# Attention scores on all 128 rows, x loads on other queues, and a new order on VectorE in a hybrid decoder layer

### Which function is being tuned?

```python
hn = _rmsnorm(x, mix_norm_w[layer])
proj = hn @ w_in[layer]
aq, ak, av, ag, hq, hf, hi, hg = jnp.split(proj, split_at, axis=-1)
aq, ak = _partial_rotary(aq, positions), _partial_rotary(ak, positions)
attn = _longnet_mixture(aq, ak, av)   # windows (128,1), (512,4), (2048,16): (window, dilation)
rec = _hgrn2_chunked(silu(hq), 1 - f, hi, log(f))   # f = lb + (1-lb)*sigmoid(hf), chunks of 64
y_attn = _head_rmsnorm(attn, ...) * silu(ag)
y_hgrn = _head_rmsnorm(rec, ...) * silu(hg)
x = x + jnp.concatenate([y_attn, y_hgrn], axis=-1) @ w_out[layer]
return _rmsnorm(x, final_norm_w)
```

### What was edited?

- Query tiles get a plane for each head: plane 0 holds the first head's 64 rows and zeros in the other 64, plane 1 the reverse. Both heads' score matmuls now read all 128 rows of the keys. The zeros are written once into each tile, by VectorE at the end of the first stage and by GpSimd at the start of the second; loads write only a head's own rows, in two transfers in place of one.
- The second block of x is loaded by GpSimd's queue, between the weights av and G, and the later blocks by ScalarE's, behind the eviction of each transposed piece. Before, all were on SP's queue. GpSimd's first weight load now waits for the third x tile and the others have no such wait.
- VectorE's order in a block of the first stage is changed; the first values of attention are asked for later in ScalarE's order.
- To make room, the final norm's weights share the tile of the staged output weights (wso), and their load waits until those are used.

```diff
@@ -179,7 +179,8 @@
 
         def stretch_tiles(i):
             kTb[i] = sb(f"kTb{i}", [128, S], BF16)
-            qTb[i] = sb(f"qTb{i}", [128, S // 2], BF16)
+
+            qTb[i] = sb(f"qTb{i}", [128, 2, S // 2], BF16)
             V4[i] = sb(f"V4_{i}", [128, 4, 5, 192], BF16)
             V1[i] = sb(f"V1_{i}", [128, 17, 192], BF16)
 
@@ -206,12 +207,11 @@
         yT = sb("yT", [128, 4, S], BF16)
         WO = sb("WO", [128, 8, 1024], BF16)
         wso = sb("wso", [128, 1024], F32)
-        fnw = sb("fnw_sb", [128, D], F32)
+        fnw = wso
         yhl = [sb(f"yhl{i}", [128, 4, 512], BF16) for i in range(2)]
         ssc = sb("ssc", [128, 2], F32)
         lnrc = sb("lnrc", [128, 2], F32)
         rstdc = sb("rstdc", [128, 2], F32)
-        junkc = sb("junkc", [128, 1024], BF16)
         psc = [ps(f"psc{i}", [128, 2, 512], F32) for i in range(2)]
         pO = [ps(f"pO{i}", [128, 2, 512], F32) for i in range(2)]
         bs.close()
@@ -353,10 +356,10 @@
             e.dma_start(out=tp[6], in_=cst_d[:, C_IDENT:C_IDENT + 256]).then_inc(s_itr, 16)
             for j in H4:
                 e.dma_start(out=xt[j][:], in_=x_v[0][:, j, :]).then_inc(s_xt[j], 16)
+            e.dma_start(out=mnw[:], in_=mnw_d).then_inc(s_mnw, 16)
             e.dma_start(out=tpi, in_=pos_d).then_inc(s_pos, 16)
             e.dma_start(out=RST[:], in_=cst_d[:, C_RST:C_RST + 512]).then_inc(s_rst, 16)
 
-            e.dma_start(out=mnw[:], in_=mnw_d).then_inc(s_mnw, 16)
             for k, t in enumerate((cosc, sinc)):
                 e.wait_ge(s_sin, k + 1)
                 e.dma_start(out=cs_d[k].rearrange("f (g i) -> g f i", g=16), in_=t).then_inc(s_cso, 16)
@@ -375,10 +378,6 @@
                     e.wait_ge(s_RO, 2 * st + k + 1)
                     e.dma_start(out=rot_v[:, 8 * k:8 * k + 8, tsl], in_=t[:]).then_inc(s_roo, 16)
 
-            e.wait_ge(s_W["ak"], 32)
-            for j in H4:
-                e.wait_ge(s_hn, j + 1)
-                e.dma_start(out=xt[j][:], in_=x_v[1][:, j, :]).then_inc(s_xt[j], 16)
             for st in range(NST):
                 tsl = slice(st * 512, (st + 1) * 512)
                 if st:
@@ -416,21 +410,10 @@
 
                 if st == NST - 1:
                     rotated_out(st)
-                    for c in H4:
-                        recurrence_out(c)
-                    for c in H4:
-                        gate_out(c)
-                else:
-                    x_rows(0)
-                    x_rows(1)
-                    recurrence_out(0)
-                    recurrence_out(1)
-                    x_rows(2)
-                    recurrence_out(2)
-                    x_rows(3)
-                    recurrence_out(3)
-                    for c in H4:
-                        gate_out(c)
+                for c in H4:
+                    recurrence_out(c)
+                for c in H4:
+                    gate_out(c)
                 if st == 0:
                     load_tables(0)
 
@@ -593,6 +576,9 @@
                 if st >= 2:
                     e.wait_ge(s_pj, 32 * (st - 1))
                 e.activation(out=hnT[st % 2][:, :, j * 128:(j + 1) * 128], in_=ptr[:].rearrange("p (c t) -> p c t", t=128), func=AF.Copy).then_inc(s_hnT, 1)
+                if 1 <= st and st + 1 < NST:
+                    e.wait_ge(s_hn, 4 * st + j + 1)
+                    e.dma_start(out=xt[j][:], in_=x_v[st + 1][:, j, :]).then_inc(s_xt[j], 16)
 
             def proj_of(st, k, u):
                 e.wait_ge(s_pj, gidx(st, k, u) + 1)
@@ -661,7 +647,7 @@
                 load_v4(e, 0)
 
             def first_values():
-                e.wait_ge(s_pj, gidx(NST - 1, "ak", 3) + 1)
+                e.wait_ge(s_pj, gidx(NST - 1, "av", 3) + 1)
                 e.dma_start(out=AM[:], in_=cst_d[:, C_AMASK:C_AMASK + 256]).then_inc(s_AM, 16)
                 load_v16(e, 0)
                 load_v1(e, 0)
@@ -767,6 +751,8 @@
                 values_a(st, 2)
                 square(st, 2)
                 values_a(st, 3)
+                if not more:
+                    first_values()
                 norm(st, 2)
                 square(st, 3)
                 norm(st, 3)
@@ -792,7 +778,10 @@
         def dve_p(e):
             def x_square(st, j):
                 n = 4 * st + j
-                e.wait_ge(s_xt[j], 16 * (st + 1))
+                if st == 1:
+                    e.wait_ge(s_x1[j], 16)
+                else:
+                    e.wait_ge(s_xt[j], 16 * max(st, 1))
                 if n:
                     e.wait_ge(s_ss, n)
                 if st:
@@ -932,17 +921,17 @@
                     for j in H4:
                         x_square(st + 1, j)
                 values(st, 0)
+                sums_of_log(st, 0)
                 values(st, 1)
-                sums_of_log(st, 0)
                 values(st, 2)
+                products(st, 0)
                 sums_of_log(st, 1)
                 values(st, 3)
-                products(st, 0)
                 sums_of_log(st, 2)
                 products(st, 1)
                 masked(st, 0)
+                products(st, 2)
                 sums_of_log(st, 3)
-                products(st, 2)
                 states(st, 0)
                 masked(st, 1)
                 products(st, 3)
@@ -965,6 +954,9 @@
                     x_norm(st + 1, 2)
                     x_norm(st + 1, 3)
             e.wait_ge(s_Y1, 4 * NST)
+            e.wait_ge(s_pj, gidx(NST - 1, "V", 3) + 1)
+            for hh in range(2):
+                e.memset(ap=qTb[0][64 - hh * 64:128 - hh * 64, hh, :], constant=0.0).then_inc(s_qz[0], 1)
             e.nop().then_inc(s_end["dve"], 1)
 
         def pool_p(e):
@@ -1017,12 +1009,13 @@
                 e.tensor_tensor(out=RO2[:], in0=ra, in1=rb, op=ALU.add).then_inc(s_RO, 1)
 
 
-            for n, k in enumerate(KINDS):
+            e.wait_ge(s_xt[2], 16)
+            for k in KINDS:
+                if k == "G":
+                    for j in H4:
+                        e.wait_ge(s_hn, j + 1)
+                        e.dma_start(out=xt[j][:], in_=x_v[1][:, j, :]).then_inc(s_x1[j], 16)
                 for m in range(2):
-                    if (n, m) == (0, 1):
-                        e.wait_ge(s_xt[1], 16)
-                    if n == 1 and m == 0:
-                        e.wait_ge(s_xt[3], 16)
                     e.dma_start(out=W[k][:, 4 * m:4 * m + 4, :], in_=win_v[:, 4 * m:4 * m + 4, WCOL[k]:WCOL[k] + 512]).then_inc(s_W[k], 16)
             for n, (t, val) in enumerate(((stC, 0.0), (attm[0], 0.0), (attm[1], 0.0), (vst[0], 1.0), (vst[1], 1.0))):
                 if n == 4:
@@ -1221,7 +1214,9 @@
             b, c = divmod(s, 4)
             i = s % 2
             e.dma_start(out=kTb[i][:, 0:HB * (b + 1)], in_=qk_d[4 + c][:, 0:HB * (b + 1)]).then_inc(s_kq[i], 16)
-            e.dma_start(out=qTb[i][:], in_=qk_d[c][:, HB * b:HB * (b + 1)]).then_inc(s_kq[i], 16)
+            for hh in range(2):
+                hp = slice(hh * 64, (hh + 1) * 64)
+                e.dma_start(out=qTb[i][hp, hh, :], in_=qk_d[c][hp, HB * b:HB * (b + 1)]).then_inc(s_kq[i], 16)
 
         def load_v16(e, s):
             b, c = divmod(s, 4)
@@ -1277,6 +1272,7 @@
                             e.wait_ge(s_WO, m)
                         e.dma_start(out=wso[:], in_=wout_v[m]).then_inc(s_wso, 16)
                 if s == 4:
+                    e.wait_ge(s_WO, 8)
                     e.dma_start(out=fnw[:], in_=fnw_d).then_inc(s_fnw, 16)
                 gates(4 * s + 2)
                 gates(4 * s + 3)
@@ -1290,15 +1286,15 @@
 
             def scores(g):
                 s = units[g][0]
-                e.wait_ge(s_kq[s % 2], 32 * (s // 2 + 1))
+                e.wait_ge(s_kq[s % 2], 48 * (s // 2 + 1))
+                e.wait_ge(s_qz[s % 2], 2)
                 rg = ring_of_unit[g]
                 if rg >= 2:
                     e.wait_ge(*ring_free[rg - 2])
                 t = psc[rg % 2]
                 for ks, qs, col, w in score_blocks(g):
                     for hh in range(2):
-                        hp = slice(hh * 64, (hh + 1) * 64)
-                        ins = e.matmul(out=t[:, hh, col:col + w], lhsT=kTb[s % 2][hp, ks], rhs=qTb[s % 2][hp, qs], start=True, stop=True)
+                        ins = e.matmul(out=t[:, hh, col:col + w], lhsT=kTb[s % 2][:, ks], rhs=qTb[s % 2][:, hh, qs], start=True, stop=True)
                 ins.then_inc(s_sc, 1)
 
             def values(g):
@@ -1451,6 +1447,9 @@
 
         def pool_b(e):
             e.wait_ge(s_pj, gidx(NST - 1, "av", 3) + 1)
+            stage_wait(e, 1, "pool")
+            for hh in range(2):
+                e.memset(ap=qTb[1][64 - hh * 64:128 - hh * 64, hh, :], constant=0.0).then_inc(s_qz[1], 1)
             se = float(np.sqrt(EPS))
             for n, (half, col, val) in enumerate(((0, 0, 1.0), (64, 0, se), (0, 1, se), (64, 1, 1.0))):
                 if n:
```

(5 more changed lines are left out.)

### What did one profiled run look like?

How to read it: one execution, slowest core, us unless ns; L and a number is a source line. 1 busy time by engine, 2 the same in 40 slices (tenths; PEclk the granted TensorE clock), 3 DMA queues, 4 the chain that set the end, 5 groups by cost and what they waited for, 6 DMA issues and landing times.

```text
span 1045.0 us, 20353 instructions; the slowest of 8 cores (1033.9 to 1045.0 us)
## 1 busy us (share of the span) xinstructions
PE 888.4 (85%) x5792; PEld 469.7 (45%) x5792; DVE 612.5 (59%) x888; ACT 619.8 (59%) x992; POOL 426.9 (41%) x518
## 2 busy tenths in 40 slices
PE   0847989989999899898998877877789989598896
PEld 0323435445454454444544444544455655343342
DVE  3346455476564655655616348567479678565665
ACT  1425556556565674656645577777688888643443
POOL 3114245545346353561534645464364574400000
PEclk9988999999999999999999988887899999899998
DMA  9992533414224143242124475366485460368986
GB/s 186 162 184 74 135 63 104 112 41 157 46 80 131 44 129 75 69 139 46 67 66 107 146 177 137 88 182 145 119 219 147 102 176 22 97 213 297 309 285 260
DMA packets 126651, 139.56 MB, mean 134 GB/s; under 512 B 67152, under 2 KB 108752, under 8 KB 126032
## 3 DMA queue, kind: packets, MB, share of 16 engines
q1 hardware_dynamic: 111424, 126.33, 42.0%
q0 software_dynamic: 8448, 8.39, 5.8%
q10 hardware_dynamic: 6672, 3.54, 1.4%
HBM read 104.42 MB, written 42.21 MB: 140 GB/s over the span
## 4 chain that ended last, share of the span: by engine, by line
PE 53%; DMA 14%; DVE 12%; issue 10%; ACT 8%; SPq 1%; ACTq 1%; POOL 1%; DVEq 1%; POOLq 0%
PE pp L456 23%; PE pp L454 7%; PE pO L1320 6%; PE psc L1301 5%; DMA W_ak<-w_in 3%; ACT P L1348 3%; DVE CUM L847 3%; DMA zt<-x 3%; PE pc L1528 2%; DMA yhl<-yh_scr 2%; PE pc L1530 2%; DMA wso<-w_out 2%; DMA qk_scr<-qst 2%; DVE acc L1406 2%; DVE Mt L855 1%
## 5 line engine op out<-in xcount | busy, mean ns | idle before, releaser
L1348 ACT ACTIVATE P<-psc 128x1024 bf16<-128x1024 f32 (+2 forms) x128 | 114.8, 953 | 23.0 <-PE psc L1301 22.8
L1301 PE MATMUL psc<-qTb,kTb 64*128 64x128 bf16 (+1 forms) x936 | 110.6, 364 | 13.1 <-ACT P L1348 8.0
L1474 POOL TENSOR_SCALAR_AFFINE_SELECT P<-P 128x512 bf16<-128x512 bf16 x128 | 89.2, 699 | 75.6 <-ACT P L1348 75.6
L1320 PE MATMUL pO<-P,V 128*128 128x128 bf16 (+1 forms) x752 | 102.6, 309 | 9.1 <-POOL P L1476 9.0
L992 POOL TENSOR_TENSOR qdec<-QS,E 128x512 bf16<-128x512 f32 x32 | 47.0, 1470 | 139.1 <-ACT E L685 115.7
L984 POOL TENSOR_SCALAR stB<-stS,gt 128x128 bf16<-128x128 f32 x96 | 56.3, 602 | 90.6 <-DVE stS L901 90.6
L1320 PEld LDWEIGHTS pO<-P,V 128*128 128x128 bf16 x752 | 77.0, 128 | 35.0 <-issue 32.4
L839 DVE CAST Vt<-pp 128x512 bf16<-128x512 f32 x32 | 22.0, 687 | 111.3 <-PE pp L454 111.3
L1528 PE MATMUL pc<-WO,yT 128*128 128x512 bf16 x256 | 68.0, 389 | 15.1 <-DMA yhl<-yh_scr 10.4
L1000 POOL TENSOR_TENSOR yh<-Y,SG 128x512 bf16<-128x512 f32 x32 | 50.1, 1582 | 71.9 <-ACT SG L618 66.7
L1476 POOL TENSOR_SCALAR_AFFINE_SELECT P<-P 128x512 bf16<-128x512 bf16 x112 | 75.6, 675 | 0.0
(11 more groups left out here) (138 smaller groups left out, 1834.7 us busy)
## 6 DMA issues: line engine op xcount, KB each, us to landing
xt<-x SPq DMA_DIRECT2D x32, 512.0 KB, 5.6
zt<-x SPq DMA_DIRECT2D x32, 512.0 KB, 9.2
out<-zt SPq DMA_DIRECT2D x32, 512.0 KB, 4.7
V<-v_scr SPq DMA_DIRECT2D x14, 768.0 KB, 8.1
v_scr<-vst SPq DMA_DIRECT2D x32, 192.0 KB, 2.3
qk_scr<-qst SPq DMA_DIRECT2D x32, 128.0 KB, 1.8
qk_scr<-kst SPq DMA_DIRECT2D x32, 128.0 KB, 1.8
yh_scr<-yh SPq DMA_DIRECT2D x32, 128.0 KB, 2.4
```

Of the source, the lines that this page charges most:

```text
L1301: ins = e.matmul(out=t[:, hh, col:col + w], lhsT=kTb[s % 2][hp, ks], rhs=qTb[s % 2][hp, qs], start=True, stop=True)
L1320: ins = e.matmul(out=pO[G % 2][:, hh, oc], lhsT=vb[:, hh * 64:hh * 64 + 128], rhs=prob(gp)[:, hh, col:col + w], start=g in opens and n_ == ...
L1348: e.activation(out=cols_of(prob(g)[:], g), in_=cols_of(psc[ring_of_unit[g] % 2][:], g), func=AF.Exp, scale=0.125).then_inc(s_exp, 1)
L1474: ins = e.affine_select(out=same, in_=same, pattern=[[0, 2], [0, 2], [1, 128]], compare_op=ALU.is_ge, fill=0.0, base=0, channel_multiplier=-1)
```

### How fast was the old version?

| | |
|---|---|
| time, median of 3 | 1047.85 us (1047.84 to 1049.44) |
| the profiled execution, its own time | 1046.57 us |
| its span on the slowest core | 1045.0 us |
| TensorE busy | 888.4 us (85%) |
| VectorE, ScalarE, GpSimd busy | 612.5, 619.8, 426.9 us |
| first stage, second, third | to about 590 us, to about 925 us, to the end |
| score matmuls (L1301) | 936: 504 of 128 columns, 432 of 256 |

### Did it help?

New time over old: 1.0564, so slower.

The changed kernel takes 1108.84 us (median of 4 runs, 1106.27 to 1109.04) against 1047.98 us before: ratio 1.0564, 95% interval 1.0537 to 1.0591. It is slower by 61 us. Some executions on 8 cores run in a slower state, with a lower granted clock on a die; the ratios are taken from the others alone.

The account below looks back on a forecast made before the run. It took transfers to bound the start, TensorE the projections and TensorE's instruction rate attention. From 1048 us it took 9 (start), 7 (projections) and 8 (clock), and added 10 (lost overlap) and 1 (clearing): 1035 us, range 1016 to 1056.

Parts of the forecast that it names:

- The overlap: Attention, dense score matmuls: with all rows used the two heads' overlap is gone, about 240 at some 55 ns more, 13 us.
- The strided ones: Attention, score matmuls with spread queries: taken to be no faster than 128-row matmuls already, so nothing was added for them.
- Its own way to end slower: Attention: granted clock stays and strided scores lose overlap too, 432 wide matmuls by 55 ns, 24 us; chance of slower 0.21.
- 10 of 13 us: Attention: of the 13 us that dense score matmuls lose with the overlap, 10 us were counted on the path.
- The clock: Attention: denser TensorE work should keep more of the high clock level, 8 us taken back, the least certain term.
- The start: Kernel's start: freeing SP's queue lets the 15.21 us query store go when its data is ready, 9 us off, all on path.
- VectorE's order: Projection stage: DVE's new order and the shorter SP queue gain 1 us in each of seven blocks, 7 us in all.
- The clearing of the planes: Writing zeros into the other head's rows of the query tiles: adds 1 us.

### Why was the prediction wrong?

The forecast was 1035 us with a range of 1016 to 1056 us, faster; the kernel took 1108.84 us, where the one before took 1047.98. The main cause is that with all 128 rows the two heads' score matmuls can no longer run beside each other, and most of them cost far more than their columns, since they read every 4th or 16th query: 240 ns in place of 128 for 128 columns. With the score matmuls alone set back to 64 rows the changed kernel took 1047.48 us; with 128 rows alone put into the old kernel it took 1102.36 us.

**The overlap.** The forecast saw it, in the dense scores (queries side by side): 61 ns for 256 columns, where the same matmuls take 114 ns on 128 rows. That was right, and it holds for the others too. Shown by the old kernel with both heads' scores in rows 0 to 63: 113.2 us busy for the 128-column scores, as with 128 rows (112.9 us) and not 61.9 us. The Trainium skill, "TensorE: Matmul & The Clock Gate", Part 3, says that small matmuls placed in different tiles of the array run concurrently. The trace agrees, at 61 against 114 ns.

**The step that failed** is "The strided ones looked no faster than 128-row ones, so I add nothing for them". The comparison was with value matmuls of 128 rows and 128 columns, some 120 ns each, whose moving operand lies side by side. But a score matmul whose queries lie 16 apart takes 240 ns by itself, and only overlap made it 128 ns. The pace of a 64-row matmul was taken for its cost. The yardstick was a slow one, too: those value matmuls write every 4th column of their PSUM tile, and the ones that write side by side took 62 ns (16 from 795.58 to 796.58 us in the trace before); that the writing sets the 120 ns is likely, and no run isolated it. By paces from the timelines the change adds

- 384 matmuls with every 16th query (48 units of 8): 128 to 240 ns, 43 us
- 192 with every 4th query and 256 columns: some 121 ns before, some 228 ns after, 21 us
- 240 dense ones of 256 columns: 61 to 114 ns, 13 us, as forecast

that is 76 us before rounding; the rest of the 84 us by which the scores' busy time grew is in the 120 narrow matmuls and at the edges of groups. The forecast had only the third line. Its own way to end slower, 1057 us, which lay outside its own range, counted the second line with the dense ones' 55 ns and had no first line.

**The share on the path.** 84 us of score time became 60.5 us of attention. TensorE's busy time within attention rose by 75.5 us (248.7 to 324.2 us), as scores also overlap other matmuls, and its idle time there fell by 15 us (53.8 to 38.8 us). The forecast's 10 of 13 us is about the same share, and was right in kind: TensorE was the pacing engine.

**The clock.** The forecast took 8 us back, since denser work should hold the high level. It did not come. Over the whole of attention TensorE was busy 82% before and 89% after, and the grant fell from 0.89 to 0.85 on the slowest core; on all eight cores it was 0.87 to 0.89 before and 0.82 to 0.85 after. What lowered it is not shown. One thing that bears on it is: with the same matmuls in the old kernel, the grant over attention was 0.83 with all 128 rows read by the scores and 0.64 with both heads in rows 0 to 63. Nor would a better clock help the spread reads: sixteen 64-row score matmuls with every 16th query took 2.06 us at a grant of 0.50 and 2.04 us at 1.00, and on 128 rows 3.83 us at 0.50 (784.00 to 787.83 us) and 3.84 us at 0.88 (778.47 to 782.31 us).

**The start.** 9 us were forecast, by freeing SP's queue, so that a store of queries leaves when its data is ready. On one and the same core (core 3, the slowest after) the second block's projections begin at 116.26 us, not 124.02: 7.8 us, nearly the size. But the mechanism has the smaller part of it: 5.1 us are there when the first block's projections begin (27.31 us, not 32.45), ahead of that store, and 2.6 us come after. On the other cores it is 1.8 to 5.8 us and then 0.9 to 4.4 us. The part ahead goes with the first loads of x: half a weight tile no longer runs beside them, since GpSimd now waits for the third x tile, which is the likely cause, though no run isolated it. In that core's chain of waits (start us, us, what), before and after:

```profile
3.38 14.57 DMA xt<-x
```
```profile
2.91 7.98 DMA xt<-x
```

So the nearness of 7.8 to 9 us is in part luck. And most of it was given back on this core; a store was what the forecast had not followed. The waits of the same core between 110 and 530 us, before:

```profile
ACT sgA L625 <- DMA sg_scr<-sgA: 16.3, 6, 3.4
...
POOL yh L1000 <- DMA yh_scr<-yh: 2.8, 8, 0.5
```

and after (us in total, times, longest):

```profile
ACT sgA L611 <- DMA sg_scr<-sgA: 26.5, 6, 5.0
POOL yh L992 <- DMA yh_scr<-yh: 26.0, 13, 3.0
...
PE pp L439 <- ACT sgA L611: 4.3, 6, 1.3
```

A store of the recurrence's result now lands in 3.8 us, not 2.3 (medians of that core; on all eight 3.8 to 4.1 and 2.1 to 2.5); GpSimd waits for the buffer, SP's in-order queue reaches the gates' stores later, ScalarE waits for its gate buffer and TensorE for its PSUM bank. The second, third and fourth block took 69.8, 70.1 and 68.7 us from first projection to first projection, where they took 68.7, 67.5 and 67.8. When the last block begins, 528.81 against 530.40 us, 1.6 us are left (0.3 to 6.2 us over the eight cores), and at the first score matmul 1.2 us (from 3.5 us earlier to 0.5 us later). That the four x loads, now issued close together by ScalarE, slow the store is likely, but no run isolated it.

**VectorE's order** was to bring 7 us. TensorE's wait for the recurrence's keys did shrink, from 17.0 us in 17 waits to 10.9 us in 6, but no block on that core became shorter by more than 0.3 us; the waits above take what this one gave. The clearing of the planes (1 us forecast) can't be told from nothing. Together the start, this order and the clearing were to gain 15 us; with the scores back on 64 rows and all of them in place the kernel took 1047.48 us beside 1045.3 us.

### What carries over to other kernels?

Before replacing matmuls of half the rows by full ones, read the pace of the group and not the duration of one, and ask whether the other half is at work at the same time: if it is, full rows cost up to 1.9 times the time, as here. The moving operand's spread can set the price of a matmul: with 128 rows and dense queries the kernel took 1030.84 us, 71.5 us less than with 128 rows and spread ones. That run computes other scores and pays nothing for the rearranging, whose cost is open, and no run had dense queries on 64 rows. Where a transfer is moved to another queue, look which store stands between it and the next buffer: here the store of the recurrence's result took 3.8 us, not 2.3.

### What did the runs show of the hardware?

- The moving operand's spread, bf16, 128 rows, at the timeline's pace: 128 columns side by side 64 ns, every 16th 240 ns; 256 columns side by side 114 ns, every 4th 226 to 228 ns. The Trainium skill, "SBUF — State Buffer", section "Door 1: The DMA port swizzle", says that consecutive accesses to one line of 16 bytes run at full bandwidth and that bf16 can be spread 8 apart for free. The cost of every 16th agrees with it; that of every 4th does not, twice the time of dense, and the measurement decides.
- A matmul bound by its spread moving operand did not follow the clock: 3.83 us for sixteen with every 16th query at a grant of 0.50, 3.84 us at 0.88.
- The weights' spread costs little: with keys side by side 110.4 and 82.5 us of score busy time, with keys spread 112.9 and 84.2; sixteen matmuls took 3.73 us (779.22 to 782.95 us) where they took 3.84 with keys spread.
- Overlap of the two halves of the array does not need alternating matmuls: with two to four of one half in a row the scores kept 62.6 and 50.3 us of busy time, against 61.9 and 50.0.
- TensorE can be busy almost throughout at the low level of its clock: with both heads' scores in rows 0 to 63, 29.21 of 30 us busy went with a grant of 0.50, that is 1.2 GHz throughout. Over attention that run had 0.64, and the same one with the scores on all 128 rows 0.83.
